# An encoder layer on eight cores: first rows transposed between modulation panels, half of the row evictions on ScalarE, and half-token up tiles in the last pass

## The edit

- Start: A's blocks 0 and 1 are normalized and transposed behind panel M2, blocks 2 and 3 behind M3, into banks that are held; their eviction has a task of its own, AV (EV ahead of the FFN), behind MA. AX of A comes after the rotation of A's first head.
- B's rows and S's rows, the rope table, ptmA and what follows are issued by SP only when the cast of the seventh modulation panel (ring_loads(6)) has landed; rope now comes after B's rows.
- V of A's first head comes ahead of the transposes of S and B, SG of A between those of B.
- ScalarE evicts the odd blocks of all prompt passes, in both places (rows_on_scalar).
- Later passes: the next pass's transposes of blocks 0, 1 and 2, 3 go behind D5, D6 and D7 (before 0 and 1, 2, 3); END comes in two halves of two blocks; ON of head 3 comes ahead of C3.
- Last pass: E is interleaved with the transposes; F0 computes three up tiles for the first 256 tokens into held banks, and F completes them with the other 256 before the rest; EX and X come within F2 to F5.
- End: END comes ahead of OUT of the block before; y of blocks 0 and 1 is made by POOL.

```diff
@@ class Pass
+    def rows_on_scalar(self, which, b):
+        return b % 2 == 1 and not self.smp
@@
 def ends(P, a):
-    return [a] if P.idx == NP - 1 else list(range(P.nb))
+    return [a] if P.smp or P.idx == NP - 1 else [a, a + 1]
+def half_tiles(P):
+    return (0, 1, 2) if P.idx == NP - 1 else ()
+def y_on_pool(P, b):
+    return P.idx != NP - 1 or b < 2
@@ first_period
-    order = [("AS", A, b) for b in range(4)] + [("AR", A, 0)]
-    order += [("M", A, i) for i in range(8)] + [("MA", A, 0)] + [("AT", A, b) for b in range(4)]
-    order += [("AS", S, 0), ("AR", S, 0)] + [("AS", B, b) for b in range(4)] + [("AR", B, 0)]
+    order = [("AS", A, b) for b in range(4)] + [("AR", A, 0)] + [("M", A, i) for i in range(3)]
+    order += [(k, A, b) for k in ("AN", "AT") for b in (0, 1)] + [("M", A, 3)] + [(k, A, b) for k in ("AN", "AT") for b in (2, 3)]
+    order += [("M", A, i) for i in range(4, 8)] + [("MA", A, 0)] + [("AV", A, b) for b in range(4)]
...
-        order += [("Q", A, a), ("QR", A, a)]
         if a == 0:
-            order += [("AT", S, 0)] + [("AT", B, b) for b in range(4)]
+            order += [("Q", A, 0), ("AS", S, 0), ("AR", S, 0)] + [("AS", B, b) for b in range(4)] + [("AR", B, 0), ("V", A, 0), ("AT", S, 0)]
+            order += [(k, B, b) for k in ("AN", "AT") for b in (0, 1)] + [("SG", A, 0)] + [(k, B, b) for k in ("AN", "AT") for b in (2, 3)]
+            order += [("QR", A, 0)] + [("AX", A, b) for b in range(4)]
+            order += [("Q", B, a), ("QR", B, a), ("Q", S, a), ("QR", S, a), ("R1", A, a), ("V", B, a), ("M", A, 8 + 3 * a)]
@@ later_period
-    order += [("R2", P, 1), ("ON", P, 1), ("V", P, 3), ("R1", P, 2), ("OT", P, 1), ("OUT", before, 0), ("Q", P, 3), ("QR", P, 3), ("SG", P, 3)]
+    order += [("R2", P, 1), ("ON", P, 1), ("V", P, 3), ("R1", P, 2), ("END", before, 2), ("OT", P, 1), ("OUT", before, 0), ("Q", P, 3), ("QR", P, 3), ("SG", P, 3)]
...
-    order += [("R2", P, 3), ("C", P, 3), ("ON", P, 3), ("OUT", before, 3), ("C", P, 4), ("C", P, 5)]
+    order += [("R2", P, 3), ("ON", P, 3), ("C", P, 3), ("OUT", before, 3), ("C", P, 4), ("C", P, 5)]
...
-            order += [("AT", nxt, b) for b in ((0, 1), (2,), (3,))[m - 5]]
+            order += [("AT", nxt, b) for b in ((0,), (1,), (2, 3))[m - 5]]
...
+    else:
+        order += [(k, P, b) for b in (0, 1) for k in ("E", "ES")] + [("ER", P, 0), ("EN", P, 0), ("EN", P, 1), ("E", P, 2), ("ET", P, 0), ("ES", P, 2)]
+        order += [("E", P, 3), ("ET", P, 1), ("ES", P, 3), ("ER", P, 2), ("EN", P, 2), ("EN", P, 3)]
+        order += [("F0", P, 0), ("F0", P, 1), ("ET", P, 2), ("F0", P, 2), ("ET", P, 3)]
+    order.append(("FH", P, 0))
     for f in range(NFF):
         order.append(("F", P, f))
+        if not nxt and 2 <= f < 6:
+            order += [("EX", P, f - 2), ("X", P, (1, f - 2))]
...
-            order += [("GL", P, b), ("GO", P, (1, b))]
+            order += [("GL", P, b), ("GO", P, (1, b)), ("END", P, b)]
             if b:
                 order.append(("OUT", P, b - 1))
-            order.append(("END", P, b))
@@ sync_program
                 if q == 0:
+                    sp.wait_ge(*ring_loads(6))
                     sp.dma_start(out=xas[:64, :], in_=xs).then_inc(xs_in, 16)
+                else:
                     sp.dma_start(out=rope[:], in_=rope_p[:, :, 0:512]).then_inc(rope_in, 16)
@@ scalar_program
-                elif kind == "ET" and P.side_by_side and a % 2:
+                elif kind in ("AV", "EV") and P.rows_on_scalar(int(kind == "EV"), a):
@@ vector_program
-                elif kind == "AT" or kind == "ET" and not (P.side_by_side and a % 2):
+                elif kind in ("AV", "EV") and not P.rows_on_scalar(int(kind == "EV"), a):
```

More of the change, by code:

```diff
@@ L212, in first_period @@
         order += [("GO", A, ch), ("GO", S, ch)]
[L213 removed]
+    order += [("LW", S, 0), ("END", A, 0), ("END", A, 2), ("END", S, 0), ("SR", nxt, 0)]
     order += [("G", B, (0, i)) for i in range(6)] + [("GO", B, 0)] + [("OUT", A, b) for b in range(4)] + [("OUT", S, 0)]
@@ L289, in task_order @@
         out.append((kind, P, a))
-        if kind in ("AT", "ET") and (kind[0] + "X", P, a) not in placed:
-            out.append((kind[0] + "X", P, a))
+        if kind in ("AT", "ET"):
+            out += [(k, P, a) for k in (kind[0] + "V", kind[0] + "X") if (k, P, a) not in placed]
     return out
@@ L871, in panel, with rows_ready @@
                 return ring_tile(u), ("pan", u)
+            def rows_ready(P, which, last):
+                for b in range(max(last - 1, 0), last + 1):
+                    if P.rows_on_scalar(which, b):
+                        t.wait_ge(act_done, act.at("hT", P.idx, which, b))
+                    else:
+                        t.wait_ge(dve_done, dve.at("hT", P.idx, which, b))
             t.wait_ge(idb_in, 16)
@@ L897, in tensor_program @@
                     nb = P.blocks[a][1]
-                    pt = open_bank("hT", p, which, a)[:].bitcast(BF16)
+                    pt = open_bank("hT", p, which, a, hold=p == which == 0)[:].bitcast(BF16)
                     xn = xnbv(P, which, a)
@@ L914, in tensor_program @@
                             i.then_inc(pe_done, pe.step(("qk", p, a, which, e), pan))
+                elif kind == "AV" and p == 0:
+                    banks.let_go(("hT", 0, 0, a))
                 elif kind == "QR":
@@ L1031, in tensor_program @@
                     wf, pan = panel(P, kind, "up", a)
+                    t0 = 256 if a in half_tiles(P) else 0
                     if a == 0:
-                        t.wait_ge(dve_done, dve.at("hT", p, 1, 2 if P.side_by_side else P.nb - 1))
-                        if P.side_by_side:
-                            t.wait_ge(act_done, act.at("hT", p, 1, 3))
+                        rows_ready(P, 1, P.nb - 1)
                     for name, off in (("fa", 0), ("fg", 128)):
-                        ps = open_bank(name, p, a)
+                        ps = bank(name, p, a) if t0 else open_bank(name, p, a)
                         for kc in range(8):
-                            i = t.matmul(ps[:, 0:T], lhsT=wf[:, kc * 256 + off:kc * 256 + off + 128], rhs=h[:, kc, 0:T],
+                            i = t.matmul(ps[:, t0:T], lhsT=wf[:, kc * 256 + off:kc * 256 + off + 128], rhs=h[:, kc, t0:T],
                                          start=kc == 0, stop=kc == 7)
                         i.then_inc(pe_done, pe.step((name, p, a), pan))
+                        if t0:
+                            banks.let_go((name, p, a))
+                elif kind == "F0":
+                    wf, pan = panel(P, kind, "up", a)
+                    if a == 0:
+                        rows_ready(P, 1, 1)
+                    for name, off in (("fa", 0), ("fg", 128)):
+                        ps = open_bank(name, p, a, hold=True)
+                        for kc in range(8):
+                            t.matmul(ps[:, 0:256], lhsT=wf[:, kc * 256 + off:kc * 256 + off + 128], rhs=h[:, kc, 0:256],
+                                     start=kc == 0, stop=kc == 7)
                 elif kind == "G":
@@ L1500, in vector_program @@
                     row_ready(P, 3, ends(P, a)[0], len(ends(P, a)), "preY", p, a)
-                elif kind == "OUT" and p == NP - 1:
+                elif kind == "OUT" and not y_on_pool(P, a):
                     v.wait_ge(act_done, act.at("yn", p, a))
@@ L1652, in gpsimd_program @@
                         q.tensor_tensor(out=xc, in0=xc, in1=tmp[:nb, b, 0:512], op=ALU.add).then_inc(pool_done, pool.step(("ffn", p, a, b)))
-                elif kind == "OUT" and p != NP - 1:
+                elif kind == "OUT" and y_on_pool(P, a):
                     (tok0, nb), x = P.blocks[a], xrows(P, a)
```

55 lines of the change are left out of this document (23 added, 32 removed).

## The computation

```python
x = layer_norm(x, ln_in_g, ln_in_b)
sh_t, sc_t, g_t, sh_c, sc_c, g_c = split(c @ w_mod + b_mod, 6)   # per sequence
h = x * (1 + sc_t) + sh_t
mix, s_new, ch_new = token_mixer(h, ...)   # 4 retention heads + gated short conv, merged by two gates
x = layer_norm(ALPHA * x + g_t * mix, ln1_g, ln1_b)
h2 = x * (1 + sc_c) + sh_c
a, gb = split(h2 @ w_up, 2)                # 2 x 2816 columns
ffn = (gelu(causal_conv3(a)) * gb) @ w_down + b_down
x = layer_norm(ALPHA * x + g_c * ffn, ln2_g, ln2_b)
```

## Where the time went without the edit

| | us |
|---|---|
| three runs | 3628.69, 3214.53, 3609.03 (median 3609.03) |
| profiled execution | 3217.16 |
| span of its slowest core (core 2) | 3215.6 |
| spans of all cores | 3190.8 to 3215.6 |
| TensorE busy | 2994.1 (93%) |
| VectorE, ScalarE, POOL busy | 1682.6, 944.1, 911.3 |
| mean granted TensorE clock, core 2 | 0.978 |

### Profiler output for the unedited kernel

The page is one execution under the profiler, slowest core; times in us unless marked ns, Lnnn a source line. Parts: engine busy times, 40 slices in busy tenths (PEclk is TensorE's granted clock), DMA queues, the critical chain, the costliest instruction groups (busy, mean ns, idle before and its releaser), DMA issues.

```text
span 3215.6 us, 51474 instructions; the slowest of 8 cores (3190.8 to 3215.6 us)
## 1 busy us (share of the span) xinstructions
PE 2994.1 (93%) x15960; PEld 1405.7 (44%) x15960; DVE 1682.6 (52%) x3460; ACT 944.1 (29%) x1593; POOL 911.3 (28%) x1055
## 2 busy tenths in 40 slices
PE   2899999989999999999999999999999999999987
PEld 1444444434444444444444444444444444444433
DVE  4565551266635646465565635555464745556155
ACT  2222331164403224132332223222241323322131
POOL 1111126335254214221431314212241214222130
PEclk9999999999999999999999999999999999999988
DMA  9466587657774435435444354444444354434433
GB/s 218 95 168 156 134 166 155 152 122 173 159 233 155 160 126 169 155 115 171 144 151 145 129 205 161 155 139 162 139 154 140 125 171 150 152 125 152 143 122 115
DMA packets 140567, 487.45 MB, mean 152 GB/s; under 512 B 17808, under 2 KB 18320, under 8 KB 139280
## 3 DMA queue, kind: packets, MB, share of 16 engines
q1 hardware_dynamic: 116320, 402.69, 37.6%
q0 software_dynamic: 22256, 81.01, 13.9%
q10 hardware_dynamic: 1728, 0.46, 0.1%
HBM read 466.87 MB, written 79.09 MB: 170 GB/s over the span
## 4 chain that ended last, share of the span: by engine, by line
PE 79%; DVE 10%; issue 4%; DMA 3%; POOL 2%; ACT 1%; SPq 0%; DVEq 0%; ACTq 0%; POOLq 0%
PE ps L1039 17%; PE ps L1052 9%; PE ps L993 8%; PE ps L1001 7%; PE ps L926 7%; PE ps L1015 7%; PE ps L935 6%; PE ps L912 5%; PE ps L1008 3%; PE ps L1027 3%; DVE st L1239 2%; PE ps L962 2%; DVE tmp L1418 1%; PE ps L975 1%; PE ps L945 1%
## 5 line engine op out<-in xcount | busy, mean ns | idle before, releaser
L1039 PE MATMUL ps<-hT,ring 128*128 128x512 bf16 x2816 | 621.3, 382 | 8.1 <-DVE hT L1318 3.4
L1039 PEld LDWEIGHTS ps<-hT,ring 128*128 128x128 bf16 x2816 | 275.6, 99 | 341.6 <-issue 20.8
L993 PE MATMUL ps<-hT,ring 128*128 128x512 bf16 x1536 | 351.4, 388 | 31.6 <-ACT onb L1165 25.7
L1464 DVE SCALAR_TENSOR_TENSOR tmp<-ps,fwt,tmp 128x511 f32<-128x511 f32 x352 | 262.9, 748 | 203.7 <-POOL tmp L1645 145.8
L1429 DVE TENSOR_TENSOR tmp<-tmp,ps 128x512 f32<-128x512 f32 x128 | 88.1, 688 | 399.0 <-PE ps L1008 185.6
L1052 PE MATMUL ps<-ring,gbuf 128*128 128x512 bf16 x1144 | 252.4, 381 | 4.3 <-DVE tmp L1484 2.0
L993 PEld LDWEIGHTS ps<-hT,ring 128*128 128x128 bf16 x1536 | 150.9, 100 | 218.6 <-issue 53.3
L912 PE MATMUL ps<-hT,ring 128*128 128x512 bf16 x1024 | 233.2, 387 | 13.5 <-DVE hT L1318 13.1
L1001 PE MATMUL ps<-hT,ring 128*128 128x512 bf16 x1024 | 232.8, 381 | 4.4 <-DMA ring<-wbf 4.4
L1209 ACT ACTIVATE tmp<-ps,fwt 128x512 f32<-128x512 f32 x176 | 136.3, 776 | 333.1 <-PE ps L1039 238.7
L926 PE MATMUL ps<-ring,hT 128*128 128x512 bf16 x1024 | 226.7, 379 | 3.2 <-DVE tr L1344 3.2
(11 more groups left out here) (205 smaller groups left out, 4135.0 us busy)
## 6 DMA issues: line engine op xcount, KB each, us to landing
ring<-wbf SPq DMA_DIRECT2D x576, 512.0 KB, 3.8
ring<-wpan POOLq DMA_DIRECT2D x94, 512.0 KB, 8.3
wbf<-ring SPq DMA_DIRECT2D x94, 512.0 KB, 8.1
xa<-xp SPq DMA_DIRECT2D x28, 512.0 KB, 10.7
yp<-xa POOLq DMA_DIRECT2D x28, 512.0 KB, 5.2
ring<-wmod POOLq DMA_DIRECT2D x24, 512.0 KB, 10.7
rs_o<-S_p SPq DMA_DIRECT2D x16, 512.0 KB, 6.4
seqrow<-grow SPq DMA_DIRECT2D x6, 1024.0 KB, 6.9
```

Of the source, the lines that this page charges most:

```text
L993: i = t.matmul(ps[:, 0:T], lhsT=wk[:, kc * 256 + off:kc * 256 + off + 128], rhs=h[:, kc, 0:T], start=kc == 0, stop=kc == 7)
L1039: i = t.matmul(ps[:, 0:T], lhsT=wf[:, kc * 256 + off:kc * 256 + off + 128], rhs=h[:, kc, 0:T], start=kc == 0, stop=kc == 7)
L1464: v.scalar_tensor_tensor(out=y[:, o + 2 - k:o + L], in0=fa[:, o:o + L - 2 + k], scalar=fwt[:, f, k:k + 1], in1=y[:, o + 2 - k:o + L], op0= ...
```

## Expected

TensorE was taken to set the pace, so only its gaps could be won. From 3217.2 us, start +2, later passes -17.9, last pass -2.5 and tail -3.3 gave 3195.5, so 3196 us; range 3180 to 3212.

## Measured

New time over old: 0.9934, so faster.

The changed kernel takes 3199.76 us (median of five runs) against 3223.07 for the kernel before, measured beside it. Two executions of the kernel before (3609.03 and 3628.69 us) and one of the changed kernel (3717.24 us, with a granted clock of 0.81 on the four cores of one die) are of a slower state, so the ratio is that of the others: 0.9934, with a 95% interval of 0.9916 to 0.9951: 16 to 27 us less. The forecast of 3196 us (3180 to 3212) and its class, within 2%, hold. The profiled execution of the changed kernel took 3194.22 us (span 3192.7 on core 2), 22.9 less than that of before; the sum said 21.7 less.

The account below looks back on a forecast made before the run.

Parts of the forecast that it names:

- The term was +2: Start of the kernel: first R2 of A at 122.5 us against 120.5, since ptmA lands late; +2 us.
- Rival 1: Start: ptmA lands by 62 and R2 of A comes at 112, so the start pays; 3186 us, chance 0.22.
- Rival 4: Start: the hold on SP's loads makes the kernel slower than before; 3222 us if ptmA lands at 98, chance 0.06.
- 1.05 us less, six times: Conv stage of later passes: ON ahead of C3 shortens TensorE's wait by 1.05 us, six times; -6.3 us.
- Two of six away, -3.4: Conv stage: two of six slow rows of 56 matmuls at the lower clock disappear after the shorter gap; -3.4 us.
- -8.5 in six passes: Second R2 of later passes: END in halves brings QR forward and removes a 1.4 us wait; -8.5 us.
- rival 2: Later passes: END's second half and OUT 0 delay the third QR by 1.5 us a pass; 3208 us, chance 0.13.
- -2.2: Ahead of E in later passes: 0.45 us of transposes lie inside the wait for the merge, five times; -2.2 us.
- +2.5: ET of later passes: ScalarE's eviction of block 1 delays EN 2 and 3 by 0.5 us, five times; +2.5 us.
- F3 starts at 86.5: Last pass: F3 starts at 86.5 against 90.4, with 2 us of lower clock counted, after second halves of 5.2 us.
- Rival 5: Last pass: the halves and the order do nothing and X costs 5 us; 3203 us, chance 0.07.
- rival 3: Tail: GO and y are held by the shared SBUF port, so the tail gives nothing; 3199 us, chance 0.08.

Follow-up runs that it names:

- the first experiment: Changed kernel with the load of ptmA issued ahead of SP's wait for the cast of M6; median first R2 of A at 118.7 us against 124.2.
- E7: Not a run but a landmark: the row of E in the last of the six later passes; from it to the first GL 131.7 us, before 131.5.
- the combined version: Changed kernel with ptmA loaded ahead of SP's wait, X spread over F2, F5, F8, F11 and all of y on VectorE; ratio 0.9889 to the kernel before.

## Review

### Why the prediction was right, and which of its steps weren't

**The mechanism of the start held, its size did not.** ptmA was forecast at 72 (72.73), M7 at 39 (39.29), Q of A at 47 (47.70), Q of B at 98.5 (97.24), R2 of A at 122.5 (123.75). The term was +2; the median core shows +4.4. Two parts were missed: the prediction stood on one core of the kernel before (120.54, median 119.8), and V of B ran at the lower clock behind the waits of R1:

```profile
114.77 8.52 PE L951 MATMUL ps<-ring,hT 128*128 128x512 bf16 x32
```

It took 8.52 where I had 7.1. The terms of the forecast are a little short, too: 116 and 7.1 make 123.1, not 122.5. Rival 1 (ptmA by 62, the start pays) did not happen; the first experiment moved the load, and then R2 comes 5.5 us earlier, at 118.7 and not at the rival's 112. Rival 4, the hold on SP as a loss, had the right sign at a small price: 1.6 us by the run without the wait.

**Conv stage.** "1.05 us less, six times": the waits are 0.97 less in the profiles (4.31 and 3.34 in the mean of 40) and 0.86 in the run that undoes it. "Two of six away, -3.4" did not come here. At 3.34 us of gap the rows behind take 13.93 us in the mean, against 14.21 in the kernel before, which is some 1.7 us in six passes; but in kernels with the same gap the mean goes from 13.73 to 14.20, so even that is hardly more than they differ among themselves. The slow rows that vanished altogether are those of E.

**END in halves.** "-8.5 in six passes", 1.4 each: 1.5 each by experiment. The third rotation was not hit, so rival 2 is out: no wait on L1379 stands in the later passes.

**Block rows.** "-2.2" for the transposes was right for the wait, which fell from 2.06 to 1.64 us, 2.1 in five passes. It left out the clock: with that the slow rows of E went, and the run that undoes it loses 5.1 us. "+2.5" for ScalarE's evictions had the wrong mechanism: no row shows a wait of TensorE for EN 2 and 3 there. The run on VectorE is 2.5 us shorter, the size that was forecast, but that is luck: its waits are no shorter, its matmuls are faster. The single experiments give 7.6 + 6.5 + 5.1 = 19.2 for five passes, and 18.3 is the measured difference. The forecast had 17.9 for all six, of which some 15 fall to these five; what it left out is mostly the clock of the rows of E.

**Last pass: the step that failed.** "F3 starts at 86.5", that is 42.1 us behind E, was wrong: the second halves start 37.6 us behind E and take 5.2 + 1.8, so F3 starts at 44.6. I had counted the lower clock once, 2 us. It came three times, at a granted clock of 0.75 in the fourth tile of E, 0.67 in the first halves and 0.58 at the start of the second:

```profile
3040.55 4.79 PE L1052 MATMUL ps<-ring,mergedT 128*128 128x512 bf16 x16
...
3049.04 5.32 PE L1075 MATMUL ps<-hT,ring 128*128 128x256 bf16 x32 [3.25 <-DVE st L1274]
```

E3 took 4.79 us where 16 matmuls take 3.6, 32 half matmuls 5.32 where 16 take 1.91 a little later, and the second halves lost 1.8 (26.04 us for the 48 halves and 88 full ones up to the bank wait, which take 24.2 at 216 ns a full one). Here the work that was laid into a wait in small pieces ran slow itself and had gaps around it. ScalarE's evictions are a part of the late start as well: with VectorE doing them the second halves start 1.1 to 2.3 us earlier. The price of X was right: two waits of 1.14 and 1.33 us, in F8 and F9, for 2.2 to 2.4 forecast. Rival 5 (the halves and the order do nothing, X costs 5 us) is refuted: the halves give 3.2, X costs 2.8, and the order of E in the run without halves costs 1.6 against the last pass of before; the sum is +0.2.

**Tail.** Forecast -3.3, measured -2.1. "The roots of block 3 stand behind OUT 1 on POOL until 3204" was the right mechanism; the roots came 9.9 us behind TensorE's last instruction on core 2, where the forecast had 8.7. The size was off by the part of rival 3: y of block 2 took VectorE 1.95 and 3.17 us beside POOL instead of 1.2 each, and POOL's second multiplication 3.13 instead of 2.35. The Trainium skill, "SBUF — State Buffer", SBUF: two separate sides, says that the pair of ports is a lock held for a whole instruction, not shared bandwidth. The trace agrees: VectorE's 3.17 us end 1.08 after POOL's 3.13, and POOL's end 2.19 after VectorE's 1.95, each close to its time alone (1.23 and 2.34).

**What hid it.** Start, last pass and tail are 6.3 us worse than forecast; E1 to E7 with -23.6 is 5.7 better than -17.9. So the total was right partly by luck, with two of its four terms off by more than half of their size.

### What to carry to other kernels

Ask of every held-back load who waits for it first: one megabyte in the wrong place cost 5.5 us of a start whose first product came 12 us earlier. A gap of TensorE had a second price here, the slower rows behind it, and small work laid into gaps paid it again. Move work off a late engine only where its new engine isn't the one that the last wait goes to.

### What was not expected of the hardware

A small difference of a gap had a large price in clock. With gaps of 1.60 to 1.90 us none of the 480 rows of E in twelve kernels was slow; with gaps of 2.04 to 2.14 us 17 of 37 and 12 of 39 were in the other two, each by 1.7 us. In the slow row shown above the granted clock was 0.62 in its first 4.1 us; in the changed kernel's row of 1552.31 it was 1.00 in the first 4 us. So 0.4 us of wait was worth 1 us a pass.

In 4 of the 14 profiled executions two neighbouring cores ran the stretch from 120 to 300 us at a lower granted clock than the other six, whatever the kernel: cores 4 and 5 in the run with the early ptmA, 6 and 7 with END in one piece, 4 and 5 with the old last pass, 2 and 3 with X spread. The first of these, and the same core in the changed kernel's own profile:

```profile
120.00:300.00 180.00, 170.64 (x1012) 80.05 (x1024) 90.96 (x234) 48.10 (x84) 19.99 (x36) 0.83 0.58 137
```

```profile
120.00:300.00 180.00, 164.50 (x1095) 81.06 (x1110) 101.11 (x261) 51.17 (x90) 22.93 (x41) 0.97 0.66 144
```

Of such a pair the later core reaches E1 16 to 18 us behind the median (633.9 against 615.9 in the first run), the other 10 to 12, and one of the two then sets the kernel's time. Why it happens to a pair was not tried.

And at E1 every core of every kernel waits for the first cast of the output panels, often some 3 us on one core of a pair and 5 to 6 on the other; here cores 4 and 5 of the combined version:

```profile
PE ps L1052 <- DMA ring<-wpan: 3.2, 1, 3.2
```

```profile
PE ps L1052 <- DMA ring<-wpan: 6.1, 1, 6.1
```

Here the one that waits less is 16.4 us faster at the end, of which 7.2 lie ahead of E1. The Trainium skill, "HBM Reference", Specifications (TRN2), says that the two cores of a domain share its bandwidth. The difference within a pair may come from that, but no run here took the sharing away, so the cause stays open.
